# Residual LayerNorm applied token tile by token tile, with the first two FFN1 groups in token-major order

## Chip, cores and metric

One Trainium2 chip; the kernel runs on 8 cores, each with its own sequence and its own share of the sampled tokens, and the cores don't exchange data. The metric is the device time of the slowest core in microseconds.

## What is computed

Two layers of a decoder. The mixers are left out here; the change is in the two residual LayerNorms and the feed-forward part.

```python
def layer_norm(x, g, b):
    mu = jnp.mean(xf, -1, keepdims=True)
    var = jnp.mean(jnp.square(xf - mu), -1, keepdims=True)
    return ((xf - mu) * lax.rsqrt(var + LN_EPS)).astype(x.dtype) * g + b
...
def decoder_layer(x, hist_a, s0, hist_c, p):
    mix, new_a, new_s, new_c, v_rows = token_mixers(x, ...)
    x = layer_norm(ALPHA * x + mix, ln1_g, ln1_b)
    h = jnp.square(jax.nn.relu(x @ w_ff1)) @ w_ff2
    x = layer_norm(ALPHA * x + h, ln2_g, ln2_b)
    return x, new_a, new_s, new_c, v_rows
```

The width is 1024, the feed-forward width 4096. Per core there are 2048 prompt tokens and 128 sampled ones.

## The kernel before

The program goes twice through both layers: first with 1024 prompt tokens, then with the other 1024 and the 128 sampled ones (NT = 1024, then 1152). Activations lie feature-major: x32 (f32) and xb (bf16) hold 8 blocks of 128 features by NT tokens, and the token tiles TT are 512, 512 and in the second half also 128 wide. The residual LayerNorm gets its sums from TensorE (ones times x and x squared); then VectorE and ScalarE normalise one feature block after the other over all NT tokens. FFN1 goes through 8 groups of 512 hidden features; each needs one weight tile from a ring of three, and each unit of it is 8 accumulating matmuls into one of 8 PSUM banks, a Square on ScalarE and a multiply on VectorE. Order within an engine is program order, and waits come from keys: all x32 of one token tile has one key, all xb of one token tile another, and scratch has keys by 64 bytes.

Of the kernel before, what the change touches and what calls it, by code (L numbers as in the profile page):

```python
# [9 lines left out]
F32 = mybir.dt.float32  # L10
BF16 = mybir.dt.bfloat16
ALU = mybir.AluOpType
AF = mybir.ActivationFunctionType
# [11 lines left out]
def I(name, *a, **k):  # L25
    return lambda e: getattr(e, name)(*a, **k)  # L26
# [200 lines left out]
def build_program():  # L227
# [45 lines left out]
    NTMAX = 1152  # L273
    st = ExitStack()
    with st:
        P = Prog(nc)

        def mk(name, n, dt):
            t = st.enter_context(nc.sbuf_tensor("s_" + name, [128, n], dt))
            esz = 4 if dt == F32 else 2  # L280
            return Buf(t, n, 0, n, esz, name, 0)

        x32 = mk("x32", 8 * NTMAX, F32)
        xb = mk("xb", 8 * NTMAX, BF16)
# [11 lines left out]
        cvec = mk("cvec", 2 * NCV, F32)  # L296
# [13 lines left out]
        def carve(n, dt):  # L310
            esz = 4 if dt == F32 else 2
            b0 = (scr_top[0] + 63) // 64 * 64
            scr_top[0] = b0 + n * esz
            assert scr_top[0] <= SCRB, ("scratch overflow", scr_top[0])
            return Buf(scr_h[dt], SCRB // esz, b0 // esz, n, esz, "scr", b0)
# [11 lines left out]
        def psbank(i):  # L327
            return Buf(pst, 4096, 512 * i, 512, 4, "ps", 2048 * i)

        def psbank_bf(i):  # L330
            return Buf(pst_bf, 8192, 1024 * i, 1024, 2, "ps", 2048 * i)
# [3 lines left out]
        def ps_next(bf=False):  # L335
            while True:
                i = ps_ctr[0] % 8
                ps_ctr[0] += 1
                if i not in ps_reserved:
                    break  # L340
            return psbank_bf(i) if bf else psbank(i)
# [17 lines left out]
        def kx32(t0):  # L359
            return [("x32", t0 // 512)]  # L360

        def kxb(t0):
            return [("xb", t0 // 512)]
# [17 lines left out]
        wtiles = []  # L381
# [10 lines left out]
        w_issued = [0]  # L392
        w_next = [0]

        def w_issue(gi):
            kind, l, c0, c1 = wtiles[gi]
            nco = c1 - c0
            slot = wring[gi % 3]
            if kind == "ff2":
                src = DAP(wff2_d, l * 4096 * 1024 + c0, [[1024, 128], [128 * 1024, 32], [1, nco]])  # L400
                dst = slot.ap(0, [[nco, 32], [1, nco]])
            else:
                dt_, ncols = {"in": (win_d, 2576), "out": (wout_d, 1024), "ff1": (wff1_d, 4096)}[kind]
                src = DAP(dt_, l * 1024 * ncols + c0, [[ncols, 128], [128 * ncols, 8], [1, nco]])
                dst = slot.ap(0, [[nco, 8], [1, nco]])
            P.dma("pool", dst, src, writes=slot.k(), dkey=("w", gi % 3))

        def w_acquire(kind, l):
            gi = w_next[0]
            while not (wtiles[gi][0] == kind and wtiles[gi][1] == l):  # L410
                gi += 1
            w_next[0] = gi + 1
            while w_issued[0] < min(len(wtiles), gi + 3):
                w_issue(w_issued[0])
                w_issued[0] += 1
            nco = wtiles[gi][3] - wtiles[gi][2]
            return wring[gi % 3], nco
# [35 lines left out]
        def layer(l, Sidx):  # L453
            nP = 1024
            has_s = Sidx == 1
            NT = nP + (128 if has_s else 0)
            TT = [(0, 512, "p"), (512, 512, "p")] + ([(1024, 128, "s")] if has_s else [])
            NCH = NT // 128
            cv = lambda col: cvec.c(l * NCV + col, 1)
# [3 lines left out]
            def xb_t(kc, t0, n):  # L463
                return xb.c(kc * NTMAX + t0, n)

            def mm_fm(wb, nco, cc0, ccn, t0, n, pb):
                for kc in range(8):
                    P.pe(I("matmul", pb.c(0, n, parts=ccn), wb.ap(kc * nco + cc0, [[1, ccn]]), xb_t(kc, t0, n),
                                                    start=(kc == 0), stop=(kc == 7)),
                         wb.k() + kxb(t0), pb.k())  # L470
# [28 lines left out]
            if has_s:  # L499
# [3 lines left out]
                for j in range(2):  # L503
                    pb = ps_next()
                    transpose(pb.c(0, 32), sta_st.ap(j * 128, [[1, 128]], parts=32), 32, sta_st.k(), pb.k())
                    P.act(I("activation", gAb.ap(j * LA + 2 + nP, [[10, 16], [1, 2]]),
                                                             pb.ap(0, [[2, 16], [1, 2]]), AF.Copy), pb.k(), gAb.k())
            wb, nco = w_acquire("in", l)
            for ci, dst in ((0, ab32), (1, ab32), (2, ac32), (3, ac32)):
                j = ci % 2  # L510
                for (t0, n, kind) in TT:
                    pb = ps_next()
                    mm_fm(wb, nco, ci * 128, 128, t0, n, pb)
                    evac_copy(dst.c(j * NT + t0, n), pb.c(0, n), pb.k(), dst.k(j * NT + t0, j * NT + t0 + n))
            wb2, nco2 = w_acquire("in", l)
            for j in range(2):
                for (t0, n, kind) in TT:
                    pb = ps_next()
# [15 lines left out]
            for j in range(2):  # L534
                for (t0, n, kind) in TT:
                    pb = ps_next()
# [7 lines left out]
            if has_s:  # L544
                stg_a = carve(256, F32)
                for j in range(2):
                    pb = ps_next()
# [27 lines left out]
            for ci, dst in ((2, B1), (3, B2)):  # L575
                for (t0, n, kind) in TT:
                    pb = ps_next()
                    mm_fm(wb2, nco2, ci * 128, 128, t0, n, pb)
                    evac_copy(dst.c(t0, n), pb.c(0, n), pb.k(), dst.k(t0, t0 + n))
            wb3, nco3 = w_acquire("in", l)  # L580
            for c in range(NCH):
                pb = ps_next()
# [4 lines left out]
            for j in range(2):  # L587
                for (t0, n, kind) in TT:
                    pb = ps_next()
# [4 lines left out]
            for (t0, n, kind) in TT:  # L594
                pb = ps_next()
                mm_fm(wb4, nco4, 0, 16, t0, n, pb)
                evac_copy(zlr.c(t0, n, parts=16), pb.c(0, n, parts=16), pb.k(), zlr.k(t0, t0 + n))
            for (t0, n, kind) in TT:
                pb = ps_next()
# [40 lines left out]
            for c in range(NCH):  # L640
                kind = "p" if c < 8 else "s"
# [24 lines left out]
            for c in range(NCH):  # L666
                kind = "p" if c < 8 else "s"
# [78 lines left out]
            if has_s:  # L746
# [3 lines left out]
                for grp in range(4):  # L750
                    for j in range(2):
                        pb = ps_next()
# [178 lines left out]
            def resid_ln(acc, gcol, bcol):  # L931
                mean_, msq_, rstd_ = lnset
                kall32 = [("x32", ti) for ti in range(len(TT))]
                kallb = [("xb", ti) for ti in range(len(TT))]
                acc.finish(mean_, msq_, rstd_)
                for fc in range(8):
                    tn = tmpn3[fc % len(tmpn3)]
                    P.dve(I("tensor_tensor", tn.c(0, NT), x32.c(fc * NTMAX, NT), mean_.c(0, NT), ALU.subtract),
                          kall32 + mean_.k(), tn.k())
                    P.dve(I("tensor_tensor", tn.c(0, NT), tn.c(0, NT), rstd_.c(0, NT), ALU.mult), tn.k() + rstd_.k(), tn.k())  # L940
                    if fc % 2 == 0:
                        P.act(I("activation", x32.c(fc * NTMAX, NT), tn.c(0, NT), AF.Identity,
                                bias=cv(bcol + fc), scale=cv(gcol + fc)), tn.k() + cvec.k(), kall32)
                    else:
                        P.dve(I("tensor_scalar", x32.c(fc * NTMAX, NT), tn.c(0, NT), cv(gcol + fc), cv(bcol + fc), ALU.mult, ALU.add),
                              tn.k() + cvec.k(), kall32)
                    P.act(I("activation", xb.c(fc * NTMAX, NT), tn.c(0, NT), AF.Identity,
                            bias=cv(bcol + fc), scale=cv(gcol + fc)), tn.k() + cvec.k(), kallb)

            def carve_ln():  # L950
                return ((carve(NT, F32), carve(NT, F32), carve(NT, F32)), [carve(NT, F32) for _ in range(3)])

            lnscr = scr_top[0]
            lnset, tmpn3 = carve_ln()
            acc1 = StatAcc(lag=6)
            for half in range(2):
                wbo, ncoo = w_acquire("out", l)
                for cc in range(4):
                    fc = half * 4 + cc
                    for (t0, n, kind) in TT:  # L960
                        pb = ps_next()
# [21 lines left out]
            scr_top[0] = mark0  # L983
            hbuf = carve(32 * NT, BF16)
            sqt = [carve(512, F32) for _ in range(2)]
            si = 0
            for g in range(8):
                wbf, ncof = w_acquire("ff1", l)
                for cc in range(4):
                    hc = g * 4 + cc  # L990
                    for (t0, n, kind) in TT:
                        pb = ps_next()
                        mm_fm(wbf, ncof, cc * 128, 128, t0, n, pb)
                        s_ = sqt[si]
                        si = 1 - si
                        P.act(I("activation", s_.c(0, n), pb.c(0, n), AF.Square), pb.k(), s_.k())
                        P.dve(I("scalar_tensor_tensor", 
                            hbuf.c(hc * NT + t0, n), pb.c(0, n), 0.0, s_.c(0, n), ALU.is_gt, ALU.mult),
                            pb.k() + s_.k(), hbuf.k(hc * NT + t0, hc * NT + t0 + n))
            acc2 = StatAcc(lag=2)  # L1000
            for oc in range(8):
                wbf, ncof = w_acquire("ff2", l)
                for (t0, n, kind) in TT:
                    pb = ps_next()
# [9 lines left out]
            lnset, tmpn3 = carve_ln()  # L1014
# [17 lines left out]
        def main_body():  # L1032
            stage(1)
            for Sidx in range(2):
# [23 lines left out]
                for l in range(int(os.environ.get('KLAYERS', '2'))):  # L1058
                    layer(l, Sidx)
# [139 lines left out]
```

How the kernel before makes its waits and increments, by code:

```python
            def body(eng):  # L146
                waited = {}
                for op in prog.ops[ename]:
                    need = {}
                    for d in op.deps:
                        if d.dkey is not None:
                            s = prog.dsem[d.dkey]
                            if d.dkey in prog.group_keys:
                                v = 16 * len(prog.dkeys[d.dkey])
                            else:
                                v = 16 * d.didx
                            k = ("d", d.dkey)
                        else:
                            s = prog.esem[d.eng]
                            v = d.cnt
                            k = ("e", d.eng)
                        if need.get(k, (None, 0))[1] < v:
                            need[k] = (s, v)
                    for k, (s, v) in need.items():
                        if waited.get(k, 0) >= v:
                            continue
                        eng.wait_ge(s, v)
                        waited[k] = v
                    ins = op.fn(eng)
                    if op.dkey is not None:
                        ins.then_inc(prog.dsem[op.dkey], 16)
                    elif op.signal:
                        ins.then_inc(prog.esem[ename], 1)
                if ename == "sp":
                    for k, lst in prog.dkeys.items():
                        v = 16 * len(lst)
                        if waited.get(("d", k), 0) < v:
                            eng.wait_ge(prog.dsem[k], v)
```

## Time and profile before

| | us |
|---|---|
| median of 2 runs | 2497.36 (2496.47 to 2498.24) |
| profiled execution, its own time | 2496.86 |
| its span on the slowest core (core 7) | 2494.9 |
| PE busy | 1768.5 (71%) |
| VectorE busy | 954.7 (38%) |
| ScalarE busy | 752.7 (30%) |
| TensorE clock granted, mean of the core | 0.840 |

Busy time is the time in which an engine works, waits not counted. The chain of waits that ended last is 67% PE, 16% VectorE and 8% ScalarE. Line 26 is the helper through which every instruction is recorded, so operations are told apart by the names of what they write and read: s_x is x32, s_xb is xb, scr is scratch, pst is PSUM, s_wr is the weight ring.

### The profile page before, as it was taken

Reading aid. Unit: us, or ns where it says so; the run is one execution under the profiler, and the core shown is the slowest. Engines: PE = TensorE matmul, PEld = TensorE weight load, DVE = VectorE, ACT = ScalarE, POOL = GpSimd, SP = SyncE. Lnnn points to the kernel's source line nnn. Section 1 sums busy time; section 2 is a strip of 40 time slices with the busy share of each in tenths; the row PEclk is TensorE's granted clock in tenths of the full one; section 3 lists DMA queues with packets and bytes.
Section 4 is the critical chain, followed back from the end, with each engine's and each line's share of the span. In section 5 each row is a group of like instructions: output and inputs, shape, how many; then the busy total and the mean of one; then the engine's idle time right before and its main releaser. Section 6 shows DMA issues by size and latency. Waiting matters only on the chain.

```text
span 2494.9 us, 28430 instructions; the slowest of 8 cores (2484.7 to 2494.9 us)
## 1 busy us (share of the span) xinstructions
PE 1768.5 (71%) x9666; PEld 905.3 (36%) x9666; DVE 954.7 (38%) x1496; ACT 752.7 (30%) x1299; POOL 106.4 (4%) x96
## 2 busy tenths in 40 slices
PE   1956669994684499954838465999674566399991
PEld 1432324441342144423424232555342333154541
DVE  1273444104454443034264435420245625543115
ACT  1223433113314432133211443321323133433124
POOL 0000000100000001100000000001000000000100
PEclk9968889996796699986958687999886687699995
DMA  7301225861311246834401121466321111146621
GB/s 154 65 11 29 34 34 68 78 75 22 47 18 17 34 68 71 79 53 144 61 8 33 22 34 18 68 68 68 52 37 25 38 19 22 17 68 69 59 26 76
DMA packets 212987, 124.21 MB, mean 50 GB/s; under 512 B 142896, under 2 KB 207568, under 8 KB 212816
## 3 DMA queue, kind: packets, MB, share of 16 engines
q0 software_dynamic: 193984, 96.61, 31.9%
q1 hardware_dynamic: 18864, 25.80, 3.3%
q8 instruction: 81, 1.33, 0.2%
q14 instruction: 58, 0.48, 0.1%
HBM read 208.31 MB, written 11.40 MB: 88 GB/s over the span
## 4 chain that ended last, share of the span: by engine, by line
PE 67%; DVE 16%; ACT 8%; issue 4%; DMA 3%; SPq 1%; DVEq 0%; ACTq 0%
PE pst L26 67%; DVE scr L26 15%; ACT scr L26 5%; ACT s_x L26 2%; DMA scr<-xp 1%; DVE s_x L26 1%; DMA s_sblk<-sblk 1%; ACT L26 1%; DMA yp<-scr 1%; SPq L26 1%; DVE s_Sbd L26 1%; DMA ngs<-scr 0%; DVEq L167 0%; ACT s_xb L26 0%; ACTq L167 0%
## 5 line engine op out<-in xcount | busy, mean ns | idle before, releaser
L26 PE MATMUL pst<-s_xb,s_wr 128*128 128x512 bf16 (+1 forms) x3920 | 751.3, 355 | 242.1 <-ACT s_xb L26 231.3
L26 PE MATMUL pst<-scr,s_wr 128*128 128x512 bf16 (+1 forms) x3200 | 618.2, 350 | 17.2 <-DVE scr L26 15.2
L26 PEld LDWEIGHTS pst<-s_xb,s_wr 128*128 128x128 bf16 x3920 | 356.4, 99 | 634.3 <-issue 280.5
L26 ACT ACTIVATE scr<-pst 128x512 f32<-128x512 f32 (+6 forms) x631 | 293.4, 494 | 752.6 <-PE pst L26 659.8
L26 PEld LDWEIGHTS pst<-scr,s_wr 128*128 128x128 bf16 x3200 | 289.0, 98 | 328.7 <-issue 31.3
L26 DVE SCALAR_TENSOR_TENSOR scr<-pst,scr 128x512 bf16<-128x512 f32 (+1 forms) x350 | 208.0, 609 | 404.5 <-ACT scr L26 399.7
L26 ACT ACTIVATE scr<-s_x 128x128 bf16<-128x128 f32 (+1 forms) x320 | 161.5, 556 | 540.6 <-PE pst L26 349.5
L26 DVE SCALAR_TENSOR_TENSOR s_x<-s_x,pst 128x128 f32<-128x128 f32 (+1 forms) x160 | 97.0, 608 | 544.7 <-PE pst L26 544.7
L26 PE MATMUL pst<-scr 128*128 128x512 bf16 (+3 forms) x1080 | 184.6, 332 | 48.8 <-DVE scr L26 30.8
L26 DVE TENSOR_TENSOR scr<-scr 128x128 bf16<-128x128 f32 (+10 forms) x224 | 176.9, 797 | 64.6 <-ACT scr L26 47.5
L26 PEld LDWEIGHTS pst<-scr 128*128 128x128 bf16 x1080 | 100.2, 108 | 131.0 <-issue 59.4
L26 POOL DMA_DIRECT2D s_wr<-w_ff x64 | 81.6, 1275 | 1380.8 <-PE pst L26 1380.8
L26 PE MATMUL pst<-scr,s_onesb 128*128 128x512 bf16 x360 | 96.6, 358 | 52.6 <-DVE scr L26 41.4
L26 PE MATMUL pst<-s_ident,scr 128*128 128x128 f32 (+4 forms) x168 | 38.1, 400 | 113.6 <-DMA scr<-xp 75.1
L26 DVE COPY scr<-pst 128x512 f32<-128x512 f32 (+3 forms) x77 | 45.7, 604 | 151.2 <-PE pst L26 135.0
L26 DVE TENSOR_TENSOR scr<-s_x,scr 128x1024 f32<-128x1024 f32 (+1 forms) x64 | 82.6, 1291 | 50.9 <-ACT s_x L26 48.1
L26 ACT ACTIVATE s_xb<-scr,s_cvec 128x1024 bf16<-128x1024 f32 (+1 forms) x64 | 82.3, 1286 | 56.5 <-DVE scr L26 56.5
L26 ACT ACT_TABLE_LOAD x40 | 51.3, 1283 | 139.4 <-PE pst L26 122.2
L26 PE MATMUL pst<-s_ident,s_x 128*128 128x128 f32 x136 | 20.3, 316 | 78.7 <-DVE s_x L26 77.2
L26 PE MATMUL pst<-s_identb,scr 128*128 128x128 bf16 x102 | 17.1, 279 | 83.0 <-DVE scr L26 82.9
L26 PE MATMUL pst<-s_wsT,scr 128*128 128x128 bf16 x136 | 18.9, 302 | 78.7 <-DVE scr L26 78.7
L26 PEld LDWEIGHTS pst<-s_ident,scr 128*128 128x128 f32 (+4 forms) x168 | 30.6, 209 | 119.7 <-issue 119.6
(59 smaller groups left out, 759.1 us busy)
## 6 DMA issues: line engine op xcount, KB each, us to landing
s_wr<-w_ff POOLq DMA_DIRECT2D x64, 1024.0 KB, 11.1
s_wr<-w_in POOLq DMA_DIRECT2D x16, 1024.0 KB, 10.4
scr<-xp SPq DMA_DIRECT2D x16, 512.0 KB, 3.6
s_wr<-w_out POOLq DMA_DIRECT2D x8, 1024.0 KB, 10.3
yp<-scr SPq DMA_DIRECT2D x16, 512.0 KB, 2.7
s_wr<-w_in POOLq DMA_DIRECT2D x4, 1056.0 KB, 10.7
scr<-stg SPq DMA_DIRECT2D x2, 512.0 KB, 4.5
ngs<-scr SPq DMA_DIRECT2D x2, 512.0 KB, 4.7
```

The source lines that it names most:

```text
L26: return lambda e: getattr(e, name)(*a, **k)
```

## The change

The LayerNorm's normalising loop goes by token tile outside and by feature block inside, with operations as wide as the tile and keys of that tile alone. VectorE writes x32 for every fourth block (before, every second), ScalarE for the others; there are four temporaries of 512 in place of three of NT. FFN1's groups 0 and 1 get their weight tiles together, and their units run tile by tile: all 8 units of both groups on the first token tile, then those on the next. Groups 2 to 7 keep their order. The LayerNorm function serves both places, before FFN1 and after FFN2; the code that follows the one after FFN2 is unchanged.

```diff
--- before.py
+++ after.py
@@ -405,12 +405,12 @@
                 dst = slot.ap(0, [[nco, 8], [1, nco]])
             P.dma("pool", dst, src, writes=slot.k(), dkey=("w", gi % 3))
 
-        def w_acquire(kind, l):
+        def w_acquire(kind, l, ahead=2):
             gi = w_next[0]
             while not (wtiles[gi][0] == kind and wtiles[gi][1] == l):
                 gi += 1
             w_next[0] = gi + 1
-            while w_issued[0] < min(len(wtiles), gi + 3):
+            while w_issued[0] < min(len(wtiles), gi + 1 + ahead):
                 w_issue(w_issued[0])
                 w_issued[0] += 1
             nco = wtiles[gi][3] - wtiles[gi][2]
@@ -933,22 +933,25 @@
                 kall32 = [("x32", ti) for ti in range(len(TT))]
                 kallb = [("xb", ti) for ti in range(len(TT))]
                 acc.finish(mean_, msq_, rstd_)
-                for fc in range(8):
-                    tn = tmpn3[fc % len(tmpn3)]
-                    P.dve(I("tensor_tensor", tn.c(0, NT), x32.c(fc * NTMAX, NT), mean_.c(0, NT), ALU.subtract),
-                          kall32 + mean_.k(), tn.k())
-                    P.dve(I("tensor_tensor", tn.c(0, NT), tn.c(0, NT), rstd_.c(0, NT), ALU.mult), tn.k() + rstd_.k(), tn.k())
-                    if fc % 2 == 0:
-                        P.act(I("activation", x32.c(fc * NTMAX, NT), tn.c(0, NT), AF.Identity,
-                                bias=cv(bcol + fc), scale=cv(gcol + fc)), tn.k() + cvec.k(), kall32)
-                    else:
-                        P.dve(I("tensor_scalar", x32.c(fc * NTMAX, NT), tn.c(0, NT), cv(gcol + fc), cv(bcol + fc), ALU.mult, ALU.add),
-                              tn.k() + cvec.k(), kall32)
-                    P.act(I("activation", xb.c(fc * NTMAX, NT), tn.c(0, NT), AF.Identity,
-                            bias=cv(bcol + fc), scale=cv(gcol + fc)), tn.k() + cvec.k(), kallb)
+                k3 = 0
+                for ti, (t0, n, kind) in enumerate(TT):
+                    for fc in range(8):
+                        tn = tmpn3[k3 % len(tmpn3)]
+                        k3 += 1
+                        P.dve(I("tensor_tensor", tn.c(0, n), x32.c(fc * NTMAX + t0, n), mean_.c(t0, n), ALU.subtract),
+                              kx32(t0) + mean_.k(t0, t0 + n), tn.k(0, n))
+                        P.dve(I("tensor_tensor", tn.c(0, n), tn.c(0, n), rstd_.c(t0, n), ALU.mult), tn.k(0, n) + rstd_.k(t0, t0 + n), tn.k(0, n))
+                        if fc % 4 != 3:
+                            P.act(I("activation", x32.c(fc * NTMAX + t0, n), tn.c(0, n), AF.Identity,
+                                    bias=cv(bcol + fc), scale=cv(gcol + fc)), tn.k(0, n) + cvec.k(), kx32(t0))
+                        else:
+                            P.dve(I("tensor_scalar", x32.c(fc * NTMAX + t0, n), tn.c(0, n), cv(gcol + fc), cv(bcol + fc), ALU.mult, ALU.add),
+                                  tn.k(0, n) + cvec.k(), kx32(t0))
+                        P.act(I("activation", xb.c(fc * NTMAX + t0, n), tn.c(0, n), AF.Identity,
+                                bias=cv(bcol + fc), scale=cv(gcol + fc)), tn.k(0, n) + cvec.k(), kxb(t0))
 
             def carve_ln():
-                return ((carve(NT, F32), carve(NT, F32), carve(NT, F32)), [carve(NT, F32) for _ in range(3)])
+                return ((carve(NT, F32), carve(NT, F32), carve(NT, F32)), [carve(512, F32) for _ in range(4)])
 
             lnscr = scr_top[0]
             lnset, tmpn3 = carve_ln()
@@ -983,20 +986,29 @@
             scr_top[0] = mark0
             hbuf = carve(32 * NT, BF16)
             sqt = [carve(512, F32) for _ in range(2)]
-            si = 0
-            for g in range(8):
+            ff_si = [0]
+
+            def ff1_unit(wbf, ncof, g, cc, t0, n):
+                hc = g * 4 + cc
+                pb = ps_next()
+                mm_fm(wbf, ncof, cc * 128, 128, t0, n, pb)
+                s_ = sqt[ff_si[0] % 2]
+                ff_si[0] += 1
+                P.act(I("activation", s_.c(0, n), pb.c(0, n), AF.Square), pb.k(), s_.k())
+                P.dve(I("scalar_tensor_tensor", hbuf.c(hc * NT + t0, n), pb.c(0, n), 0.0, s_.c(0, n), ALU.is_gt, ALU.mult),
+                      pb.k() + s_.k(), hbuf.k(hc * NT + t0, hc * NT + t0 + n))
+
+            wf0 = w_acquire("ff1", l)
+            wf1 = w_acquire("ff1", l, ahead=1)
+            for (t0, n, kind) in TT:
+                for g, (wbf, ncof) in ((0, wf0), (1, wf1)):
+                    for cc in range(4):
+                        ff1_unit(wbf, ncof, g, cc, t0, n)
+            for g in range(2, 8):
                 wbf, ncof = w_acquire("ff1", l)
                 for cc in range(4):
-                    hc = g * 4 + cc
                     for (t0, n, kind) in TT:
-                        pb = ps_next()
-                        mm_fm(wbf, ncof, cc * 128, 128, t0, n, pb)
-                        s_ = sqt[si]
-                        si = 1 - si
-                        P.act(I("activation", s_.c(0, n), pb.c(0, n), AF.Square), pb.k(), s_.k())
-                        P.dve(I("scalar_tensor_tensor", 
-                            hbuf.c(hc * NT + t0, n), pb.c(0, n), 0.0, s_.c(0, n), ALU.is_gt, ALU.mult),
-                            pb.k() + s_.k(), hbuf.k(hc * NT + t0, hc * NT + t0 + n))
+                        ff1_unit(wbf, ncof, g, cc, t0, n)
             acc2 = StatAcc(lag=2)
             for oc in range(8):
                 wbf, ncof = w_acquire("ff2", l)
```

## Rows read from the trace of the kernel before

**Rows 1.** Timeline (start, length in us), LayerNorm and FFN1, first half, layer 0

```profile
302.65 1.22 DVE L26 TENSOR_TENSOR scr<-s_x,scr 128x1024 f32<-128x1024 f32 x1
...
333.84 112.00 PE L26 MATMUL pst<-s_xb,s_wr 128*128 128x512 bf16 x512 [36.28 <-ACT s_xb L26]
```

**Rows 2.** Timeline, last LayerNorm, 1152 tokens, and the transposes behind it

```profile
2437.45 1.35 DVE L26 TENSOR_TENSOR scr<-s_x,scr 128x1152 f32<-128x1152 f32 x1
...
2471.12 9.91 PE L26 MATMUL pst<-s_ident,s_x 128*128 128x128 f32 x64 [41.35 <-DVE s_x L26]
```

**Rows 3.** Groups by form, ScalarE and VectorE: busy us, mean ns, idle before, releaser

```profile
L26 ACT ACTIVATE s_xb<-scr,s_cvec 128x1152 bf16<-128x1152 f32 x32 | 42.9, 1340 | 29.7 <-DVE scr L26 29.7
L26 ACT ACTIVATE s_xb<-scr,s_cvec 128x1024 bf16<-128x1024 f32 x32 | 39.5, 1233 | 26.8 <-DVE scr L26 26.8
...
L26 DVE TENSOR_TENSOR scr<-s_x,scr 128x1024 f32<-128x1024 f32 x32 | 39.2, 1224 | 24.2 <-ACT s_x L26 23.0
...
L26 DVE TENSOR_TENSOR scr<-scr 128x512 f32<-128x512 f32 x32 | 21.3, 688 | 19.4 <-ACT scr L26 18.6
```

## Prediction

> The change acts at the eight residual LayerNorms. Each is a stretch in which the matrix engine stands still, 36.3 us with 1024 tokens [rows 1] and 41.4 us with 1152, where the last rows show its tail [rows 2]; the rest of those stops is the statistics, which stay. What bounds it is a chain: subtract, multiply, write x32 on ScalarE, and only then the next subtract, because all of a token tile's x32 carries one dependency key (the subtracts sat idle 24.2 us, nearly all for x32) [rows 3].
>
> The per-tile form keeps that key. With 512 tokens a VectorE operation takes 0.69 us; my estimate for ScalarE is 0.81 (107 ns less per 128 tokens, from 1.23 at 1024) [rows 3]. With three hand-overs of 0.1 a block takes about 2.5 us, and 2.25 where VectorE writes x32: 19.4 us per tile, 39 for two, against the 31.2 from first subtract to first matmul [rows 1]. The 128-token tile adds about 10.5: 49.5 against 33.7 [rows 2]. So a LayerNorm gets longer, by about 8 us in the first half of the kernel and by 15 in the second.
>
> Against that, FFN1 may begin after the first tile. A unit is 8 matmuls at 0.22 us [rows 1]; but its evacuation stands behind the rest of the LayerNorm on both engines, so eight units fill the eight banks and then it stops: 14 us are hidden, and some 1.5 us are lost until the first bank is free. Before FFN1 that gives +5 us twice in the first half and -2 us twice in the second. The four LayerNorms after FFN2 have almost nothing to overlap (one or two units, or the first transposes): -6 and -7 us in the first half, -11 and -14 in the second. In all 10 - 4 - 38 = -32 us; I shade this to -27, since the ScalarE length is extrapolated.
>
> The strongest way to the other side: if ScalarE's half-width writes are shorter and the two engines pipeline better than the keys suggest, the LayerNorms stay as long as before and 14 us are gained four times, less the bank waits: about 2450 us.
>
> Likeliest 2524 us, range 2500 to 2542. Faster by over 2%: 0.01; within 2%: 0.92; slower by over 2%: 0.07.

## The result, and the profile after

The changed kernel took 2539.5 us median (2536.99 us at best) against 2498.25 us for the kernel before, run beside it: a ratio of 1.0161, 95% interval 1.0149 to 1.0173. That is 40 us slower, clear of noise and within 2%. Some executions of either kernel, and of the experiments, were disturbed and longer; the ratios leave them out, so they can differ a little from what the medians give. The profiled execution took 2537.49 us.

From the page of the kernel after: the slowest core's span, and busy us (share of the span) and instructions of each engine.

```profile
span 2535.6 us, 29262 instructions; the slowest of 8 cores (2531.6 to 2535.6 us)
...
PE 1788.5 (71%) x9666; PEld 911.5 (36%) x9666; DVE 976.1 (38%) x1696; ACT 827.9 (33%) x1483; POOL 106.4 (4%) x96
```

TensorE issues the same 9666 matmuls, for 20 us more of busy time, and its idle time is 21 us longer. The matmuls and transposes right behind the eight LayerNorms make up 19 of the 20 us: they now start slowly two or three times instead of once (FFN1 of the first half, layer 0: 15.83 + 98.54 us against 112.00). Nearly all of that runs while TensorE would otherwise wait, and is no loss: 64 of the 512 matmuls are done before the second tile is ready, which at 0.215 us each (112.00 us less 1.8 for its one slow start, over 512) leaves 98.2 of the 112.00 us, and 98.54 are measured.

The timeline of the first LayerNorm and the head of FFN1, kernel after, first half, layer 0 (start and length in us; in brackets the idle time before and what ended it). It answers to [rows 1].

```profile
303.57 0.68 DVE L26 TENSOR_TENSOR scr<-s_x,scr 128x512 f32<-128x512 f32 x1
...
309.40 0.69 DVE L26 TENSOR_TENSOR scr<-scr 128x512 f32<-128x512 f32 x1
310.25 0.81 ACT L26 ACTIVATE s_x<-scr,s_cvec 128x512 f32<-128x512 f32 x1 [1.04 <-DVE scr L26]
...
311.16 0.69 DVE L26 TENSOR_TENSOR scr<-s_x,scr 128x512 f32<-128x512 f32 x1 [1.06 <-ACT s_x L26]
...
323.61 15.83 PE L26 MATMUL pst<-s_xb,s_wr 128*128 128x512 bf16 x64 [25.13 <-ACT s_xb L26]
...
342.88 1.06 ACT L26 ACTIVATE scr<-pst 128x512 f32<-128x512 f32 x2
343.56 1.29 DVE L26 SCALAR_TENSOR_TENSOR scr<-pst,scr 128x512 bf16<-128x512 f32 x2 [0.89 <-ACT scr L26]
```

One block of the serial chain reads from 309.40 to 311.16: multiply on VectorE, x32 on ScalarE, and only then the next subtract. The first tile is done after 20 us and the matmuls begin at 323.61, 11 us earlier than before, counted from the first subtract (20.0 us against 31.2). They run 64 matmuls (8 units), then stand 5 us: ScalarE and VectorE normalise the second tile first, and only at 342.88 take up the first Square and multiply, which free a bank at 344.40 (next view).

TensorE's own timeline of the kernel after, the rest of that FFN1 and the head of the next layer's input projection:

```profile
344.40 98.54 PE L26 MATMUL pst<-s_xb,s_wr 128*128 128x512 bf16 x448 [4.95 <-DVE scr L26]
...
586.77 3.57 PE L26 MATMUL pst<-s_xb,s_wr 128*128 128x512 bf16 x8 [25.05 <-ACT s_xb L26]
606.38 21.28 PE L26 MATMUL pst<-s_xb,s_wr 128*128 128x512 bf16 x88 [16.04 <-DVE scr L26]
```

The same for the second half, FFN1 and the next input projection:

```profile
1513.62 16.45 PE L26 MATMUL pst<-s_xb,s_wr 128*128 128x512 bf16 x64 [27.98 <-ACT s_xb L26]
1545.07 113.26 PE L26 MATMUL pst<-s_xb,s_wr 128*128 128x512 bf16 x704 [15.00 <-DVE scr L26]
...
1820.84 3.57 PE L26 MATMUL pst<-s_xb,s_wr 128*128 128x512 bf16 x8 [26.04 <-ACT s_xb L26]
1840.45 3.57 PE L26 MATMUL pst<-s_xb,s_wr 128*128 128x512 bf16 x8 [16.04 <-ACT s_xb L26]
1851.01 22.82 PE L26 MATMUL pst<-s_xb,s_wr 128*128 128x128 bf16 x128 [6.99 <-ACT s_xb L26]
```

And the kernel before at the same places:

```profile
600.83 23.53 PE L26 MATMUL pst<-s_xb,s_wr 128*128 128x512 bf16 x96 [36.20 <-ACT s_xb L26]
```

```profile
1522.88 127.39 PE L26 MATMUL pst<-s_xb,s_wr 128*128 128x512 bf16 x768 [41.75 <-ACT s_xb L26]
...
1826.13 26.25 PE L26 MATMUL pst<-s_xb,s_wr 128*128 128x512 bf16 x144 [39.38 <-ACT s_xb L26]
```

At 586.77 only one unit of 8 matmuls finds its operands; then TensorE waits 16 us more for the second tile, where before it waited once, 36.2 us. At 1820.84 the same, and again 7.0 us at 1851.01 for the third tile. The units of 8 matmuls run at half speed: 3.57 us for 8 is 0.45 us each, where 112 us for 512 is 0.22 [rows 1].

The group of subtracts by form, kernel after (busy us, mean ns of one, idle before and its releaser), as [rows 3]:

```profile
L26 DVE TENSOR_TENSOR scr<-s_x,scr 128x512 f32<-128x512 f32 x128 | 88.4, 691 | 103.0 <-ACT s_x L26 101.0 <-DVE s_x L26 0.5
```

The subtracts of 512 tokens wait 101 us for ScalarE's x32, where those of 1024 waited 23.0 [rows 3]. Over all forms, the waits of VectorE (total us, times, longest) give for the kernel before

```profile
DVE scr L26 <- ACT s_x L26: 48.1, 32, 1.9
```

and for the kernel after

```profile
DVE scr L26 <- ACT s_x L26: 118.7, 120, 1.3
```

The narrow tile of the second half, kernel after, timeline: its first subtract, an x32 write of the second block with the subtract that waits for it, and the first Square behind the tile.

```profile
1532.59 0.28 DVE L26 TENSOR_TENSOR scr<-s_x,scr 128x128 f32<-128x128 f32 x1
...
1534.79 0.49 ACT L26 ACTIVATE s_x<-scr,s_cvec 128x128 f32<-128x128 f32 x1 [0.55 <-DVE scr L26]
...
1535.39 0.29 DVE L26 TENSOR_TENSOR scr<-s_x,scr 128x128 f32<-128x128 f32 x1 [0.75 <-ACT s_x L26]
...
1543.55 1.06 ACT L26 ACTIVATE scr<-pst 128x512 f32<-128x512 f32 x2
```

Eight blocks for 128 tokens take from 1532.59 to 1543.55, 11 us. That is over half of what a 512-token tile costs (19.5 to 19.8 us), for a quarter of the tokens. The whole LayerNorm runs from its first subtract, kernel after,

```profile
1493.30 0.68 DVE L26 TENSOR_TENSOR scr<-s_x,scr 128x512 f32<-128x512 f32 x1
```

to that Square, 50.3 us; in the kernel before it ran from

```profile
1488.80 1.35 DVE L26 TENSOR_TENSOR scr<-s_x,scr 128x1152 f32<-128x1152 f32 x1
```

to the first matmul at 1522.88, 34.1 us.

The last LayerNorm, kernel after, which answers to [rows 2]:

```profile
2482.52 6.37 PE L26 MATMUL pst<-s_ident,s_x 128*128 128x128 f32 x32 [27.53 <-DVE s_x L26]
...
2513.66 3.66 PE L26 MATMUL pst<-s_ident,s_x 128*128 128x128 f32 x16 [24.77 <-ACT scr L26]
```

The transposes of the first tile are early (2482.52) and stop after 32, again for want of banks; the rest starts at 2513.66, after the whole LayerNorm.

How far the kernel after lies behind the one before, by the starts of like work in the two traces (from the last matmuls of the statistics ahead of a LayerNorm to the first stage that follows the matmuls behind it, or to the end), gives the share of each LayerNorm; a minus is a gain:

| LayerNorm | first half | second half |
|---|---|---|
| before FFN1, layer 0 | -3.8 us | +3.5 us |
| after FFN2, layer 0 | +6.2 us | +13.4 us |
| before FFN1, layer 1 | -4.6 us | +3.9 us |
| after FFN2, layer 1 | +6.1 us | +15.5 us |

The other stages add half a microsecond; all in all 40.7 us, the difference of the two spans. The four places after FFN2 make 41.2 of it.

### The profile page after: what moved, and what is told of

The parts are those of the page before. It is cut to its first block, busy times and chain, and to the rows that moved or that the text cites. A ratio compares the mean times of both kernels' runs of the same rounds, so it can differ in the third digit from the quotient of the medians.

```text
span 2535.6 us, 29262 instructions; the slowest of 8 cores (2531.6 to 2535.6 us)
## 1 busy us (share of the span) xinstructions
PE 1788.5 (71%) x9666; PEld 911.5 (36%) x9666; DVE 976.1 (38%) x1696; ACT 827.9 (33%) x1483; POOL 106.4 (4%) x96
## 4 chain that ended last, share of the span: by engine, by line
PE 63%; DVE 17%; ACT 10%; issue 5%; DMA 3%; SPq 1%; DVEq 1%; ACTq 0%
PE pst L26 63%; DVE scr L26 16%; ACT scr L26 5%; ACT s_x L26 4%; DMA scr<-xp 1%; ACT L26 1%; DMA s_sblk<-sblk 1%; DVE s_x L26 1%; DMA yp<-scr 1%; SPq L26 1%; DVE s_Sbd L26 1%; DVEq L167 1%; DMA ngs<-scr 0%; ACTq L167 0%; DVE s_wsT L26 0%
## 5 line engine op out<-in xcount | busy, mean ns | idle before, releaser
L26 PE MATMUL pst<-s_xb,s_wr 128*128 128x512 bf16 (+1 forms) x3920 | 766.8, 360 | 247.4 <-ACT s_xb L26 180.1
L26 DVE SCALAR_TENSOR_TENSOR scr<-pst,scr 128x512 bf16<-128x512 f32 (+2 forms) x350 | 207.2, 609 | 354.1 <-ACT scr L26 349.2
L26 DVE TENSOR_TENSOR scr<-scr 128x512 f32<-128x512 f32 (+7 forms) x320 | 192.2, 606 | 71.9 <-ACT scr L26 45.6
L26 DVE TENSOR_TENSOR scr<-s_x,scr 128x512 f32<-128x512 f32 (+1 forms) x160 | 97.8, 611 | 121.2 <-ACT s_x L26 118.7
L26 ACT ACTIVATE s_xb<-scr,s_cvec 128x512 bf16<-128x512 f32 (+1 forms) x160 | 118.1, 738 | 37.6 <-DVE scr L26 37.6
L26 ACT ACTIVATE s_x<-scr,s_cvec 128x512 f32<-128x512 f32 (+1 forms) x120 | 89.8, 748 | 114.6 <-DVE scr L26 114.6
L26 PE MATMUL pst<-s_ident,s_x 128*128 128x128 f32 x136 | 26.2, 372 | 95.3 <-DVE s_x L26 52.4
```

## Experiments

Every ratio is to the kernel before, run beside the experiment. The changed kernel stands at 1.0161, about 2537.5 us.

### The LayerNorm after FFN2 put back

```diff
-            lnset, tmpn3 = carve_ln()
-            resid_ln(acc2, 93, 101)
+            lnset = (carve(NT, F32), carve(NT, F32), carve(NT, F32))
+            tmpn3 = [carve(NT, F32) for _ in range(3)]
+            resid_ln(acc2, 93, 101, wide=True)
```

With `wide=True` the function runs the loop of before.

> The LayerNorm after FFN2 goes back to its form of before (all tokens at once, VectorE writing every second block); the one before FFN1 and the FFN1 order stay as changed. Theory A, the loss sits at the LayerNorms that have nothing to overlap with: between the two traces these four places cost 6.2 + 6.1 + 13.4 + 15.5 = 41 us, so this kernel comes back to about 2496 us, 0.1% under the kernel before (the first half gains 4 to 6 us per LayerNorm before FFN1, the second loses 3.5 each). Theory B, the FFN1 side costs (second slow start of the matmuls, weight tiles issued later): most of the loss stays, 2520 us or more.

Measured: 2496.86 us, ratio 0.9996 (0.9984 to 1.0008). TensorE's timeline of this kernel, FFN1 of layer 0 and the input projection of layer 1:

```profile
321.82 15.82 PE L26 MATMUL pst<-s_xb,s_wr 128*128 128x512 bf16 x64 [25.12 <-ACT s_xb L26]
342.61 98.54 PE L26 MATMUL pst<-s_xb,s_wr 128*128 128x512 bf16 x448 [4.97 <-DVE scr L26]
...
596.13 23.80 PE L26 MATMUL pst<-s_xb,s_wr 128*128 128x512 bf16 x96 [36.19 <-ACT s_xb L26]
```

FFN1 looks as in the changed kernel (64 matmuls, a stop of 5 us, 448 matmuls); the projection's wait is again one of 36.19 us. The whole loss is gone, so theory A holds and theory B falls: what the change does before FFN1 comes to nothing on balance (gains of 3.8 and 4.6 us against losses of 3.5 and 3.9).

### A key per tile and block for x32, in the changed kernel

```diff
         def kx32(t0):
-            return [("x32", t0 // 512)]
+            return [("x32", t0 // 512, b) for b in range(8)]
...
-                              kx32(t0) + mean_.k(t0, t0 + n), tn.k(0, n))
+                              [("x32", ti, fc)] + mean_.k(t0, t0 + n), tn.k(0, n))
```

The LayerNorm's two writes of x32 get the same key of one block; everything else asks for all eight.

> The changed kernel with one key per token tile and feature block for x32 inside the LayerNorm, so that a subtract no longer waits for ScalarE's write of the block before. Theory K, the serial chain through that key is what makes the tiled form long: a block of 512 falls from 2.55 us to VectorE's own 1.58 (2.23 where it also writes x32), 13.9 us per tile, 28 instead of 39 for two tiles and about 35 instead of 50 with the third; the stop of 5 us inside FFN1 vanishes in the first half. Sum: 2 x 11 + 2 x 15 after FFN2 and about the same again before FFN1, some 100 us: 2435 us. Rival F, fixed costs of twice as many and half as long instructions: the same key taken from the kernel before would bring as much or more, so this kernel stays slower than that one by 20 us or more.

Measured: ratio 0.9679 (0.9632 to 0.9725), median 2430.07 us, best run 2411.03 us. The ratio rests on three runs: 2411.03, 2411.20 and 2430.07 us. The timeline of this kernel in the first LayerNorm:

```profile
305.25 0.68 DVE L26 TENSOR_TENSOR scr<-s_x,scr 128x512 f32<-128x512 f32 x1
...
306.04 0.69 DVE L26 TENSOR_TENSOR scr<-scr 128x512 f32<-128x512 f32 x1
...
306.65 0.68 DVE L26 TENSOR_TENSOR scr<-s_x,scr 128x512 f32<-128x512 f32 x1
```

Its group of subtracts:

```profile
L26 DVE TENSOR_TENSOR scr<-s_x,scr 128x512 f32<-128x512 f32 x128 | 87.7, 685 | 0.0
```

And TensorE, FFN1 of layer 0 and the next projection:

```profile
315.67 112.47 PE L26 MATMUL pst<-s_xb,s_wr 128*128 128x512 bf16 x512 [18.29 <-ACT s_xb L26]
...
565.14 3.54 PE L26 MATMUL pst<-s_xb,s_wr 128*128 128x512 bf16 x8 [18.21 <-ACT s_xb L26]
577.73 21.34 PE L26 MATMUL pst<-s_xb,s_wr 128*128 128x512 bf16 x88 [9.05 <-DVE scr L26]
```

The subtracts no longer wait at all (0.0 us of idle, where it was 103.0), and a block whose x32 ScalarE writes takes 1.40 us (305.25 to 306.65) where it took 2.55. FFN1 begins 7 us earlier than in the changed kernel, counted from the first subtract (at 302.46 here), and runs its 512 matmuls without a stop. Theory K holds; it put such a block at 1.58 us and the whole gain at 100 us, and by the ratios the gain is 120.

### The same finer keys in the kernel before

```diff
-                kall32 = [("x32", ti) for ti in range(len(TT))]
...
                 for fc in range(8):
+                    kall32 = [("x32", ti, fc) for ti in range(len(TT))]
                     tn = tmpn3[fc % len(tmpn3)]
```

with `kx32` as above.

> The kernel before with the same finer x32 keys in its LayerNorm, all else as before. Theory K: a pair of blocks falls from 7.57 us to VectorE's own 4 x 1.33 + 0.9 = 6.2, 5.5 us per LayerNorm with 1024 tokens and about 6 with 1152; eight of them, 45 us: 2453 us. The tiled form with the same keys should then be ahead by 15 to 20 us, where with the shared key it is 40 behind. Rival F: the two are in the same order as with the shared key, the tiled one 20 us or more behind.

Measured: 2440.21 us, ratio 0.9769 (0.9752 to 0.9787). Its groups of subtracts:

```profile
L26 DVE TENSOR_TENSOR scr<-s_x,scr 128x1152 f32<-128x1152 f32 x32 | 43.2, 1351 | 0.0
...
L26 DVE TENSOR_TENSOR scr<-s_x,scr 128x1024 f32<-128x1024 f32 x32 | 39.0, 1218 | 0.0
```

No idle time here either, where the 1024-token form had 24.2 us [rows 3]. This form gains 57 us from the keys (45 were expected), where the tiled one gains about 120 (1.0161 to 0.9679). With fine keys the tiled form is ahead, 0.968 against 0.977, intervals apart (by best runs 2411.03 against 2439.61 us); with the shared key it is 1.6% behind. Rival F, by which the order would not turn, falls.

### VectorE writes every second block again, in the changed kernel

```diff
-                        if fc % 4 != 3:
+                        if fc % 2 == 0:
```

> The changed kernel with VectorE writing x32 for every second block, as before the change, in place of every fourth. With the shared key a 512-token block takes 2.25 us with VectorE as the writer and 2.55 with ScalarE, a 128-token one 1.25 and 1.43: two more blocks per tile give 0.6 us for each of 16 wide tiles and 0.4 for each of 4 narrow ones, 11 us: about 2526 us, so the choice of writer is a quarter of the loss. If the writer doesn't matter (ScalarE's write hidden behind other work), 2537 us.

Measured: 2520.29 us, ratio 1.0088 (1.0070 to 1.0106), 18 us better than the changed kernel. The timeline of the first LayerNorm, one block that VectorE writes and the next subtract:

```profile
305.08 0.69 DVE L26 TENSOR_TENSOR scr<-s_x,scr 128x512 f32<-128x512 f32 x1 [1.01 <-ACT s_x L26]
...
306.68 0.55 DVE L26 TENSOR_SCALAR s_x<-scr,s_cvec 128x512 f32<-128x512 f32 x1
...
307.33 0.69 DVE L26 TENSOR_TENSOR scr<-s_x,scr 128x512 f32<-128x512 f32 x1
```

A block whose x32 VectorE writes takes 2.25 us (305.08 to 307.33), where ScalarE's take 2.50 to 2.55, as expected; its write lasts 0.55 in place of 0.81. The choice of writer matters. 11 us were expected; in the trace a 512-token tile gets 0.72 us shorter and the 128-token one 0.47, which is 13 us over 16 and 4 of them. Where the other 5 come from stays open.

### The second half's LayerNorm in two tiles, 512 and 640

```diff
-                for ti, (t0, n, kind) in enumerate(TT):
+                for (t0, n) in ((0, 512), (512, NT - 512)):
+                    k32, k16 = (kx32(0), kxb(0)) if t0 == 0 else (kall32[1:], kallb[1:])
```

The loop uses k32 and k16 as its keys, and the temporaries are 640 wide.

> The changed kernel with the LayerNorm of the second half in two tiles, 512 and 640 wide, in place of 512, 512 and 128; the first half and FFN1 are as changed. Theory N, in the second half most of the loss is the narrow tile, a chain of eight blocks of 1.43 us (1.25 where VectorE writes x32) for 128 tokens: folded into its neighbour they cost 0.37 us a block, so each LayerNorm of the second half gets 8 us shorter, four times, less 2 us of a unit that no longer starts early: about 2506 us. Rival: the second half loses for another reason, such as the long stop of the matmuls (15 us) and their slow restart or late weight tiles: 2530 us or more.

Measured: 2509.13 us, ratio 1.0050 (1.0034 to 1.0066). The timeline of this kernel in the second half, the wide tile:

```profile
1515.07 0.83 DVE L26 TENSOR_TENSOR scr<-s_x,scr 128x640 f32<-128x640 f32 x1 [1.12 <-ACT s_x L26]
...
1518.00 0.82 DVE L26 TENSOR_TENSOR scr<-s_x,scr 128x640 f32<-128x640 f32 x1 [1.18 <-ACT s_x L26]
...
1536.49 8.72 PE L26 MATMUL pst<-s_xb,s_wr 128*128 128x512 bf16 x27 [7.12 <-DVE scr L26]
```

A block of 640 takes 2.93 us (1515.07 to 1518.00) where 512 take 2.55; the stop inside FFN1 falls from 15.0 us to 7.1. Without a chain of its own for the narrow tile, 28 of the 40 us are gone. Theory N holds, and its 2506 us was close.

### FFN1 in its order of before, LayerNorm tiled

```diff
-            wf0 = w_acquire("ff1", l)
-            wf1 = w_acquire("ff1", l, ahead=1)
-            for (t0, n, kind) in TT:
-                for g, (wbf, ncof) in ((0, wf0), (1, wf1)):
-                    for cc in range(4):
-                        ff1_unit(wbf, ncof, g, cc, t0, n)
-            for g in range(2, 8):
+            for g in range(8):
```

Inside this loop stands the code of before.

> The changed kernel with FFN1's groups in their order of before (group by group, token tiles innermost). Theory A, the reorder is what gives the tiled LayerNorm something to overlap with: without it the LayerNorms before FFN1 lose as those after FFN2 did, 6 us in the first half and 13 in the second, where with it they gain 4 to 6 and lose 3.5: 2 x 11 + 2 x 10 more, about 2579 us. Theory B, the reorder itself costs (a second slow start of the matmuls, weight tiles issued later): 2537 us or less.

Measured: 2579.33 us, ratio 1.0331 (1.0309 to 1.0353). TensorE's timeline of this kernel, FFN1 in the second half, layer 0:

```profile
1536.28 3.57 PE L26 MATMUL pst<-s_xb,s_wr 128*128 128x512 bf16 x8 [27.99 <-ACT s_xb L26]
1555.90 3.57 PE L26 MATMUL pst<-s_xb,s_wr 128*128 128x512 bf16 x8 [16.05 <-ACT s_xb L26]
1566.46 73.73 PE L26 MATMUL pst<-s_xb,s_wr 128*128 128x128 bf16 x432 [6.99 <-ACT s_xb L26]
```

The pattern of the places after FFN2: 8 matmuls, 16 us of waiting, 8 matmuls, 7 us of waiting. The reorder is worth 42 us to the tiled LayerNorm, as theory A had it (2579 us); it is no part of the loss.

## Why the prediction was right

The forecast was 2524 us with a range of 2500 to 2542, within 2% at a chance of 0.92. The change took the kernel to 2539.5 us, ratio 1.016: inside the range and the class, near the upper end.

The main cause of the loss is a serial chain. In the LayerNorm all of a token tile's x32 (the f32 activations) has one dependency key, so each block's subtract on VectorE waits until the block before has been written, by ScalarE in most blocks. Cutting the work into tiles repeats that chain for each tile: 16 blocks of 2.50 to 2.55 us (2.25 where VectorE writes x32) in place of 8 of 4.0 us (3.6 where VectorE writes) with 1024 tokens, and in the second half 8 more of 1.43 or 1.25 for the 128 tokens of the narrow tile. With the key made one per block, and nothing else altered, the changed kernel fell from 1.016 to 0.968 of the time before; the kernel before, given the same keys, took 2440.21 us, 57 less, so the tiled form has more of this chain. The loss shows where almost nothing overlaps: with only the LayerNorm after FFN2 put back to its old form the kernel took 2496.86 us, ratio 0.9996.

Point by point:

- That the LayerNorm is bound by this chain, and gets longer when tiled, was right. The lengths were right too: a block was put at about 2.5 us and took 2.50 to 2.55; ScalarE's half-width write was extrapolated to 0.81 us and took 0.81. Two 512-token tiles were put at 39 us and took 39. With the narrow tile 49.5 us were put against 33.7, and 50.3 were measured against 34.1.
- That a half-width instruction costs more than half was read from two rows (0.69 against 1.22 us). The Trainium skill gives a rule for it in "VectorE: DVE Perf Modes", on the trn2 errata: each instruction that reads SBUF pays a fixed extra latency, and an f32 tensor_tensor add takes (N + 151) / 0.96 ns. Estimated by that rule, 512 columns are 691 ns and 128 are 291; the trace of the subtracts has means of 691 and 292, so it agrees.
- That eight units of FFN1, of 8 matmuls each, would fill the eight PSUM banks and then stop was right: 64 matmuls, then a stop of 5 us with 1024 tokens and 15 us with 1152. The 1.5 us until the first bank is free was right as well (342.88 to 344.40).
- Before FFN1 in the first half, gains of 5 us each were put; they were 3.8 and 4.6. After FFN2 in the first half, losses of 6 and 7 us were put; they were 6.2 and 6.1.
- In the second half the terms of the sum came out too small, and that is arithmetic and not mechanism. The forecast's own lengths make the LayerNorm 15.8 us longer (49.5 less 33.7). Before FFN1, with 14 us hidden and 1.5 lost, that is a loss of 3.3 us each; 2 were entered, and 3.5 and 3.9 were measured. After FFN2 in layer 0, with two units of 1.7 us hidden, it is 12.3; 11 were entered, and 13.4 were measured. At the end of the kernel 14 were entered and 15.5 measured. Together 7 us are missing here, of the 9 by which the entered sum of 32 fell short of the 41 between the two spans. Letting the narrow tile join its neighbour brought the kernel to 2509.13 us, 28 us better.
- What was mis-sized besides is the shading. From the sum of 32 us 5 were taken off because the ScalarE length was extrapolated; that length was exact, and with 32 the forecast would have been 2529. Both slips point the same way, and only the width of the range covered them.
- The sum had no term for slow starts of TensorE, and it needed none. After each stop TensorE comes back at the lower of its two clock levels (3.57 us for a unit of 8 matmuls, which takes 1.7 at full clock), and the change cuts one stop into two or three. But the additional slow starts fall into time in which the second tile is not ready anyway: behind the last stop the 448 matmuls took 98.54 us, and 448 of the 512 before, with the one slow start that they also had, come to 98.2. No run took the clock away by itself; this is read from the two traces.
- The forecast had no term of its own for the move of x32 from VectorE to ScalarE in every fourth block; it was inside the block lengths. With that alone undone the kernel took 2520.29 us, 18 us better. This and the narrow tile's 28 us are parts of the same chain, each taken out alone; no run took out both.
- FFN1's new order is no part of the loss: with the old order put back and the LayerNorm left tiled the kernel took 2579.33 us, 42 us more.
- The strongest rival had shorter ScalarE writes and the two engines pipelining better than the keys suggest, at 2450 us. The shared key ruled it out. Once the key was made finer, the two engines did overlap and the tiled kernel reached 2411 us at best (median 2430): two 512-token tiles took 25.5 us in place of 39, with ScalarE's writes as long as before.

## What to carry to other kernels

Before cutting a stage into tiles so that the next may start early, read what its blocks wait for. If it is a chain of hand-overs, each tile repeats the chain, and a 128-wide remainder costs over half of a 512-wide tile; take the false dependency out first (here 57 us without any tiling), and then the tiling pays as well (about 1% more). While the chain stands, tile only where the stage behind has several units of work for the first tile, and let a remainder join its neighbour; whether both still hold once the chain is gone, no run here tried.

## What the runs showed of the hardware

A stop of 5 us inside FFN1 was followed by a second slow start. Busy time and granted clock of four stretches of the changed kernel, through the stop inside FFN1:

```profile
core 6: us, PE busy (x) PEld busy (x) DVE busy (x) ACT busy (x) POOL busy (x), PEclk, DMA share, GB/s
339.40:344.40 5.00, 0.05 (x2) 0.03 (x2) 2.83 (x6) 3.30 (x6) 0.00 (x0) 1.00 0.00 0
344.40:346.00 1.60, 1.60 (x4) 0.55 (x5) 1.35 (x3) 1.25 (x3) 0.00 (x0) 0.52 0.00 0
346.00:348.00 2.00, 2.00 (x6) 0.76 (x5) 1.68 (x3) 1.66 (x3) 0.00 (x0) 0.53 0.00 0
348.00:350.00 2.00, 2.00 (x11) 0.91 (x10) 1.57 (x3) 1.48 (x4) 0.00 (x0) 1.00 0.00 0
```

The column PEclk reads 1.00 during the stop, when TensorE did nothing, and 0.52 and 0.53 in the 3.6 us after the restart, before it comes back to 1.00: that is the 1.2 GHz level and then the 2.4 GHz one. Before the stop the matmuls had run 12 us at full clock (0.99 granted from 327.20 to 339.40). The Trainium skill ("TensorE: Matmul & The Clock Gate", on what is actually happening) gives these two levels, the lower one after idleness; the trace agrees. The restart made these matmuls about 1.8 us longer, half of the 3.6 us at the lower level.

Independent VectorE instructions start closer together than dependent ones. A multiply that needs the subtract before it starts 0.79 us after that one's start; a subtract that needs nothing of the multiply before it starts after 0.61 us (306.04 to 306.65 with the finer keys), although each lasts 0.69. So taking the false wait out gave 1.40 us a block where twice the dependent distance is 1.58. The Trainium skill ("Vector Engine (DVE) Microarchitecture Reference", on measured stream behaviour on trn2) gives about 75 ns per instruction after queue overlap beside 1.04 ns a column; estimated from these, 512 columns are 608 ns, and the trace's 0.61 us agrees.
